# The turn of the hidden block behind a whole pair of weight slots, and the steps that follow it on ScalarE and VectorE moved

**Profiler page.** One profiled execution on the slowest core, in us unless ns is written; L12 is line 12 of the kernel. 1 busy time (PEld: TensorE's weight loads), 2 busy tenths in 40 slices (PEclk: granted clock), 3 DMA queues, 4 the chain that ended last, 5 costly groups with the idle time before them and its releaser, 6 DMA issues.

```text
span 2147.0 us, 28335 instructions
## 1 busy us (share of the span) xinstructions
PE 2133.2 (99%) x9894; PEld 1772.7 (83%) x9894; DVE 1462.1 (68%) x1608; ACT 1110.3 (52%) x1241; POOL 15.4 (1%) x14
## 2 busy tenths in 40 slices
PE   8999999999999999999999999999999999999999
PEld 7888878888888888888888888888888888888887
DVE  5887756888888886444455555568888888864443
ACT  5466555555556554444444444555555555543332
POOL 0001000000000000000000000000000000000000
PEclk9999999999999999999999999999999999999999
DMA  7554456666666665666666666656666666666665
GB/s 225 157 142 143 136 167 186 202 189 195 199 192 195 195 195 189 193 187 196 190 188 191 187 187 189 188 182 196 196 193 193 198 197 187 195 195 194 191 193 166
DMA packets 234758, 401.55 MB, mean 187 GB/s; under 512 B 15040, under 2 KB 56128, under 8 KB 234688
## 3 DMA queue, kind: packets, MB, share of 16 engines
q1 hardware_dynamic: 233824, 399.30, 60.7%
q10 hardware_dynamic: 864, 1.30, 0.2%
HBM read 398.45 MB, written 2.10 MB: 187 GB/s over the span
## 4 chain that ended last, share of the span: by engine, by line
PE 98%; DVE 1%; ACT 0%; issue 0%; DMA 0%; SPq 0%; ACTq 0%; DVEq 0%
PE ps L695 14%; PE ps L697 14%; PE ps L696 14%; PE ps L470 14%; PE ps L472 14%; PE ps L471 14%; PE ps L441 6%; PE ps L446 3%; PE ps L504 2%; PE ps L623 0%; PE ps L561 0%; PE ps L632 0%; PE ps L613 0%; DMA res<-in_x 0%; DVE w_lo L1196 0%
## 5 line engine op out<-in xcount | busy, mean ns | idle before, releaser
L873 ACT ACTIVATE w_hi<-stage 128x1024 fp32r<-128x1024 f32 x748 | 791.3, 1060 | 949.3 <-PE ps L472 504.6
L1196 DVE TENSOR_TENSOR w_lo<-stage,w_hi 128x1024 fp32r<-128x1024 f32 x748 | 908.3, 1223 | 541.9 <-ACT w_hi L873 531.1
L695 PE MATMUL ps<-w_hi,xs 128*128 128x512 f32 x1144 | 447.2, 391 | 0.0
L697 PE MATMUL ps<-w_hi,xs 128*128 128x512 f32 x1144 | 445.3, 389 | 0.0
L696 PE MATMUL ps<-w_lo,xs 128*128 128x512 f32 x1144 | 445.2, 389 | 0.0
L470 PE MATMUL ps<-w_hi,hs 128*128 128x512 f32 x960 | 375.6, 391 | 0.3
L472 PE MATMUL ps<-w_hi,hs 128*128 128x512 f32 x960 | 373.7, 389 | 0.0
L471 PE MATMUL ps<-w_lo,hs 128*128 128x512 f32 x960 | 373.5, 389 | 0.0
L697 PEld LDWEIGHTS ps<-w_hi,xs 128*128 128x128 f32 x1144 | 214.8, 188 | 44.9
L696 PEld LDWEIGHTS ps<-w_lo,xs 128*128 128x128 f32 x1144 | 214.9, 188 | 44.2
L695 PEld LDWEIGHTS ps<-w_hi,xs 128*128 128x128 f32 x1144 | 214.8, 188 | 44.2
(11 more groups left out here) (175 smaller groups left out, 1691.2 us busy)
## 6 DMA issues: line engine op xcount, KB each, us to landing
stage<-in_w_gate SPq DMA_DIRECT2D x176, 512.0 KB, 3.8
stage<-in_w_up SPq DMA_DIRECT2D x176, 512.0 KB, 4.3
stage<-in_w_down SPq DMA_DIRECT2D x176, 512.0 KB, 3.7
stage<-in_conv_w_in SPq DMA_DIRECT2D x96, 512.0 KB, 3.9
stage<-in_attn_w_in SPq DMA_DIRECT2D x48, 512.0 KB, 3.8
stage<-in_attn_w_out SPq DMA_DIRECT2D x32, 512.0 KB, 4.1
stage<-in_conv_w_out SPq DMA_DIRECT2D x32, 512.0 KB, 3.7
stage<-in_attn_w_in SPq DMA_DIRECT2D x32, 256.0 KB, 3.2
```

The lines of the kernel that those rows point to most:

```text
L695: pe.matmul(ps[:, bank, :], hi, b_hi, start=start, stop=False)
L697: return pe.matmul(ps[:, bank, :], lo, b_hi, start=False, stop=stop)
L873: nc.scalar.activation(w_hi[:, j % RING, :], stage[:, j % RING, :], ACT.Copy).then_inc(hi_done, 1)
L1196: tt(w_lo[:, p, :], stage[:, p, :], f32(w_hi[:, p, :]), ALU.subtract).then_inc(lo_done, 1)
```

**Starting point.**

| | us |
|---|---|
| median of 3 runs | 2148.09 (2148.08 to 2148.96) |
| the profiled execution | 2148.96 |
| its span, first to last instruction | 2147.0 |
| PE busy | 2133.2 (99%) |
| DVE busy | 1462.1 (68%) |
| ACT busy | 1110.3 (52%) |
| granted clock of PE, mean | 1.000 |

**Computes.**

```python
def _swiglu(h, w_gate, w_up, w_down):
    return (jax.nn.silu(h @ w_gate) * (h @ w_up)) @ w_down
```

**Modification.** PE's turn of the hidden block (in the first unit, of the residual block) moves from between the two slots of pair 1 to behind both, that is from after slot 2 to after slot 3. ACT's `hidden_high` moves from after hi 6 to after hi 5. DVE's `hidden_low` moves from between `mix_weights` and lo 6 to after lo 5, ahead of `mix_weights`; the explicit wait for `hid_made` ahead of `mix_weights` goes. `take_up` moves from after lo 1 to after lo 2.

```diff
@@
-            def plain_pair(n, kp, bank_free, between=None):
+            def plain_pair(n, kp, bank_free):
...
                     mm.then_inc(slot_used, 1)
-                    if side == 0 and between is not None:
-                        between()
@@
-                        elif kp == 1:
-                            plain_pair(n, kp, bank_free,
-                                       (lambda: turn_res(q, 3)) if first_time else lambda: turn_hidden(units - 1))
                         else:
                             plain_pair(n, kp, bank_free)
+                        if kp == 1:
+                            if first_time:
+                                turn_res(q, 3)
+                            else:
+                                turn_hidden(units - 1)
@@
                     return {0: [lambda: take_p1(done + i, n)], 2: [lambda: silu(done + i, q)],
-                            6: [lambda: hidden_high(done + i, i)]}
+                            5: [lambda: hidden_high(done + i, i)]}
@@
-                    return {0: [lambda: take_mixed(done + i)], 1: [lambda: take_gate(done + i, n), lambda: take_up(done + i, n)],
-                            3: [lambda: hid(done + i, q)]}
-
-                def unit(i, steps, after_sums=None):
+                    return {0: [lambda: take_mixed(done + i)], 1: [lambda: take_gate(done + i, n)],
+                            2: [lambda: take_up(done + i, n)], 3: [lambda: hid(done + i, q)],
+                            5: [lambda: hidden_low(done + i, i)]}
+
+                def unit(i, steps):
@@
-                            if s == 0 and after_sums is not None:
-                                dve.wait_ge(hid_made, 2 * (done + i))
                             mix_weights(first, i, j, count)
-                            if s == 0 and after_sums is not None:
-                                after_sums()
@@
                 unit(0, before)
                 with dve.Fori(1, BLOCKS) as i:
-                    unit(i, unit_steps(i - 1), lambda: hidden_low(done + i - 1, i - 1))
-                last = BLOCKS - 1
-                return merged(unit_steps(last), {6: [lambda: hidden_low(done + last, last)]})
+                    unit(i, unit_steps(i - 1))
+                return unit_steps(BLOCKS - 1)
```

**Estimate beforehand.** PE (TensorE), carrying 98% of the chain with no idle in the loop, was taken as the bound. 20 x (1.35 + 0.05) = 28.0 us plus 0.6 for first units gave 28.6, so 2176.7 us, range 2165 to 2188.

**Outcome.** Change in run time: +1.5%.

| | before | after |
|---|---|---|
| median of 4 runs, us | 2148.09 (2147.66 to 2148.96) | 2181.55 (2180.02 to 2181.72) |
| ratio to before | | 1.0152, 95% interval 1.0140 to 1.0166 |
| span of the profiled execution, us | 2147.0 | 2179.0 |
| granted clock, mean | 1.000 | 0.999 |

The change makes the kernel 33.5 us slower; 28.6 were forecast. Every instruction that was there before is there after (28335 both times), and the groups that fill the span take as long as they did, within 1%: what has grown is waiting. The list of PE's waits, which held nothing of the feed-forward loop, now begins with it. Columns: who waited for whom, total us, times, longest us.

The account below looks back on a forecast made before the run.

Parts of the forecast that it names:

- The chain (2) and (3): Slot 3's end to slot 6: turn, hidden_high, hidden_low, mix_weights, lo 6 outlast PE's work; 1.35 us wait per unit.
- The hops: Pauses before hidden_high on ACT, 0.15 us, and hidden_low on DVE, 0.28 us, with register instructions behind the wait.
- the rival of short hops: Before hidden_low, register instructions run ahead of the waits: 20.2 us slower in all, 2168.3 us; chance 0.14.
- The restart: PE at slot 6 after its wait: 0.10 us to start plus 0.08 to the next matmul, weight load not pulled ahead.
- Term (4), take_up: At slot 1, bank P3 is emptied one lo later but hidden: 0, at most 0.4 us per unit.
- The rival "later waits too": DVE's lateness also shows at slots 12, 13 or P3: 8 us more, 2184.7 us; chance 0.17.
- the prediction's own last sign: In the profile after: wrong if PE has no idle at slot 6, or has it at slots 1, 12 or 13 too.
- The first unit: turn_res 2.72 us later delays lo 12 before slot 12: 0.3 us per layer (0 to 0.9), 0.6 in all.
- The clock: Behind each new wait PE runs at a slower pace for 6.5 us: 62 us in all, 2239 us; chance 0.01.
- Not slower: The chain from slot 3's end to slot 6 fits into PE's 6.34 us of work: 2148.1 us; chance 0.04.

Follow-up runs that it names:

- experiment 2: Kernel before the change, with only hidden_low done ahead of mix_weights: 2148.39 us, ratio 1.0003.
- experiment 5: Changed kernel with both turns (turn_hidden, turn_res) back between slots 2 and 3: 2147.95 us, ratio 1.0000.
- experiment 9: Kernel before the change, with turn_hidden behind slot 3 (turn_res not) and hidden_low ahead of mix_weights: 2175.87 us, ratio 1.0129.
- experiment 1: Kernel before the change, with only the turn (and turn_res) moved behind slot 3: 2149.21 us, ratio 1.0005.
- experiment 3: Changed kernel with hidden_low again between mix_weights and lo 6; turn, hidden_high and take_up stay moved: 2150.28 us, ratio 1.0011.
- experiment 6: Changed kernel with turn_hidden one slot later, behind slot 4 (turn_res stays behind slot 3): 2272.60 us, ratio 1.0581.
- experiment 10: Changed kernel with turn_hidden in the middle of slot 4, behind its products into P2: 2231.10 us, ratio 1.0390.
- experiment 4: Changed kernel with take_up after lo 1 again: 2177.64 us, ratio 1.0139.
- experiment 7: Changed kernel with only the first unit's turn, turn_res, between slots 2 and 3 again: 2178.82 us, ratio 1.0145.

**Why the prediction was right, and where a term was off.**

**What bounds the kernel.** That PE had nothing to gain in the loop and everything to lose was right. Experiments 2 and 5 give engines their waits in other places without moving the time, and DVE's saved wait for loads was worth nothing.

**The chain (2) and (3).** Right in its place, its members and its size. It was forecast from the turn's start to PE's restart as 714.28 - 706.67 = 7.61 us and is 725.45 - 717.90 = 7.55. DVE's idle time ahead of hidden_low, forecast as some 4 us, is 5.15, but it enters no sum. The wait at slot 6 was forecast as 1.35 us and is 1.30; with t_lo's 0.06 and small remainders a unit costs 1.40 by the forecast and 1.41 by experiment 9. Experiments 1, 2, 3 and 5 show that it takes both halves, the late turn and mix_weights behind hidden_low, and experiments 6 and 10 that past the point where the chain is longer than PE's 6.34 us each further us of delay is paid in full.

**The hops.** The choice between 0.03 and 0.28 us for DVE's start was decided by one inference, that the register instructions stand behind the wait, drawn from ACT's row. The row after has 0.26, the same instruction outside the loop 0.03. So the inference was right, and the rival of short hops falls: its 2168.3 also lies 7.6 us under what experiment 9 measured for the chain alone.

**The restart.** 0.10 to start and 0.08 after was forecast; the trace has 0.06 and 0.10. PE's first weight load behind the wait starts at 725.45, with the matmul, after 1.46 us without any:

```profile
723.80 0.19 PEld L697 LDWEIGHTS ps<-w_hi,xs 128*128 128x128 f32 x1
725.45 0.19 PEld L695 LDWEIGHTS ps<-w_hi,xs 128*128 128x128 f32 x1 [1.46 <-DVE w_lo L1196]
```

It was not pulled past the wait. The Trainium skill ("TensorE: Matmul & The Clock Gate", "Step-by-step: what each phase is for") says that loads are pulled ahead of running matmuls. The trace agrees where no wait stands between: the load for the matmul of 724.02 starts at 723.80, while the matmul before it (723.79, shown with 0.39 us) runs. In front of slot 6 no load started until the wait was over.

**Term (4), take_up: mis-sized.** It was put at 0 with up to 0.4 us per unit. The waits for P3, slot 1's bank, come in about half of the looped units, at 0.05 to 0.4 us each. Most show only in the row of the weight loads, in 12 units of 20:

```profile
PEld ps L695 <- DVE total L1483: 5.1, 12, 0.8
```

By the timelines they make 2.0 us outside the first looped units, and experiment 4 finds 3.9 us for take_up's place with those included. One such unit: P3 is emptied by the first of take_up's two adds, and slot 1, due at 709.47 (0.23 after the matmul of 709.24), starts 0.14 late and its second matmul 0.10 more:

```profile
708.87 1.41 DVE L1483 TENSOR_TENSOR total<-ps,total 128x512 f32<-128x512 f32 x2
709.61 0.50 PE L695 MATMUL ps<-w_hi,xs 128*128 128x512 f32 x1
709.94 0.39 PE L696 MATMUL ps<-w_lo,xs 128*128 128x512 f32 x1
```

That add starts 2.1 us after the unit's slot 0 here; in experiment 3, where DVE is on time, it starts after 1.56 to 1.65 in every later unit. The forecast had counted 0.5 us of cover for a DVE that comes into the unit on time; it overlooked how often DVE, once it has idled 5 us behind slot 5, is still late ten slots later. Experiment 3, where take_up stands late but DVE is not held up, has no such wait in the later units; nor has experiment 4, where DVE is held up and take_up stands early. The rival "later waits too" named this and priced it at 8 us, four times the 2.0 that it made outside the first looped units; slots 12 and 13, where it looked first, stayed free of waits. So a part of this rival came true beside the forecast's own mechanism, and by the prediction's own last sign (idle at slot 1 as well) it was wrong in this term. The measured 2181.6 lies 4.9 us above the forecast and 3.1 below this rival: the number alone would not tell the two apart, the rows of waits do.

**The first unit: mis-sized.** Forecast 0.6 us at its slot 12; measured 2.7 (experiment 7). By the timelines the delay of forms_high and forms_low did not show at slot 12, which lo 12 reaches in time, but goes on through the second mixed pair to the evictions and shows at slots 0 and 1 of the next unit, 1.7 us in layer 0 and 1.0 in layer 1. The bound of 0.9 per layer was too low for both. The part at slot 1, 1.3 us of the two layers, needs take_up's late place as well: in experiment 4 only the waits at slot 0 are left.

The parts close: the chain 28.2 (experiment 9), take_up 3.9, turn_res 2.7, less 1.3 for slot 1 of the first looped units, which the last two share, make 33.5 us. The medians' differences are good to 1 us at best, so that they close to the tenth is chance.

**The clock.** Behind the waits of the changed kernel the granted clock stays at 1.00, as in the stretch behind the one at 725.45:

```profile
725.40:729.80 4.40, 4.35 (x19) 3.46 (x20) 4.40 (x4) 2.71 (x4) 0.00 (x0) 1.00 0.74 223
```

So this rival fell. But its small chance was partly luck: the reason given, that one such wait did not bear it out, says nothing of longer ones, and they lie near: at 2.8 us from start to start it fell in 16 of 20 cases, at 4.1 in 20 of 20. The Trainium skill ("TensorE: Matmul & The Clock Gate", "What's actually happening") says that the throttled clock is the default and activity releases it; experiments 6 and 10 agree, with 0.43 us per matmul instead of 0.23 behind the wait. Had the chain been half a slot longer, the forecast would have missed by this as well.

**Not slower.** No experiment with both halves of the change came out at 2148; the chain's engine time alone is 7.1 us.

**What to carry to other kernels.**

Before a step is moved later, follow its result to the next instruction that the bounding engine waits for, through each engine's own order, and add up durations and hops (the pauses from the end of one instruction to the start of the one that waits for it) against the work that the bounding engine has in that stretch: here 7.6 against 6.3 us. Two moves that were each free here cost 28 us together, as one lengthens the chain and the other starts it later. Where an order must change, keep what depends only on loads (mix_weights) ahead of what waits for another engine (hidden_low).

**What the runs showed of the hardware that was not expected.**

A pause of PE costs more than its length once it is long enough: 20 waits of 1.4 us from start to start left the clock at 1.00; of 20 waits of 2.8 us 16 were followed by 7 to 9 matmuls at 0.43 us, though not always from the first one on; all 20 waits of 4.1 us were followed by 5 to 14 of them, 1.8 us lost per wait on top of it. And the two instructions in the hardware loop whose addresses come from registers (hidden_high, hidden_low) started 0.15 (ACT) and 0.26 us (DVE) after what they waited for, as their register instructions ran only then; the same two instructions outside the loop, with no register instructions, started 0.04 and 0.03 us after.
